# Chunk inverses of a gated delta rule by 32x32 tiles instead of 64x64, with a regrouped mean, a reordered gate and row stage, and an earlier head norm

## Chip, cores and metric

The kernel runs on one core of a Trainium2 chip, in one launch. The metric is device microseconds of that core for one execution.

## What is computed

Two transformer blocks on one sequence of 256 tokens and width 2048, all in float32. The first is a conformer convolution and a squared-ReLU MLP; the second a mixer of 8 heads of gated delta rule and 8 heads of block attention (MoBA), cross attention, and a convolutional FFN. The change lies in the layer norm of the conformer and in the mixer. Of the delta rule, cut to what matters (C = 64 tokens a chunk):

```python
G = jnp.cumsum(g, axis=-1)
decay = jnp.exp(jnp.where(tri_incl, G[..., :, None] - G[..., None, :], NEG))
A = jnp.where(tri_strict, jnp.einsum('bhnid,bhnjd->bhnij', kb, k) * decay, 0.0)
T = lax.linalg.triangular_solve(eye + A, ..., left_side=True, lower=True)   # (I + A)^-1, 64x64
u = jnp.einsum('bhnij,bhnjd->bhnid', T, v * beta[..., None])
w = jnp.einsum('bhnij,bhnjd->bhnid', T, kb * jnp.exp(G)[..., None])
```

## The kernel before, in words

**Layout.** Features lie on the 128 partitions, tokens (T = 256, two tiles TT of 128) on the free axis. A weight product takes 4 chunks of 512 columns; its weights come in slots of 256 rows (512 KB) through four raw buffers. ACT rounds a slot to w_hi (`act_hi`, L491), the vector engine (DVE) or, for every second slot in the mixer, POOL makes w_lo (L498, L506), and TensorE (PE) multiplies hi by hi, hi by lo and lo by hi: `pe_product`, 24 matmuls of 256 columns a slot, at L539. The conformer's first products and those of the memory are plain float32 (`pe_plain_product`, L561 and L564).

**Order.** Each engine's program is written out by hand. Everything that is not a weight product is a generator that does a piece and yields; `Threads.step()` is called after each slot on each engine and runs every live generator once, in the order in which they were started (`start_first` puts one ahead of the others). So "one step later" is one slot later. On PE the step stands behind the slot's matmuls, on ACT behind its `act_hi` and on DVE behind its `dve_lo`, four slots ahead. Small results go through a ring of four PSUM banks.

**Conformer.** `add_to_mean` (L932) sums the convolved features over partitions with a matrix of ones (L936), two tiles of 256 columns for each of eight blocks; ACT scales it (L1070), DVE centres (L1217), ACT squares, DVE adds, PE sums for the variance (L961), beside the product "values" (L561). Then comes the product cc_out, which needs the normed operand block by block.

**Gates.** `pe_gates`, `act_gates` and `dve_gates` (L1415, L1469, L1517) start at the second block of the input projection: token column, the 16 rows of b and a (L1437, whose low weights DVE makes at L1521), turned (L1446, from ACT's copy at L1484), the log decay g (DVE L1537), and its sums in a chunk (L1456 to L1464). Beside them run the convolution's taps (DVE L2325) and silus (ACT L2238).

**Delta rule.** `side_work` starts `pe_delta`, `act_delta`, `dve_delta` and `pool_delta` at step 22, for four heads (group 0), then for the other four, 29 steps each. Sums of squares of q and k in column strips (L1582), turned (L1589); their logs (ACT L1747 and L1748) and unit factors (L1751); DVE L1850 to L1856 make half_log and three factors and L1863 adds half_log on the diagonal of g by column; PE L1596 sums that into rows, DVE L1869 makes the log of the decay. Then kk and qk (L1603, L1607), A (DVE L1880), its transposes (L1614).

The inverse of I + A doubles its blocks: `inv` and its transpose `u` start as the identity less the first subdiagonal (level 1, `first` in `dve_delta`), and for each level n from 2 to 6 (`LEVELS`) `off` is the part of A turned between the two halves of each block of 2^n, y = off times inv (PE L1634), inv -= u y and u -= y u (PE L1644, L1648; DVE L1898 to L1905). Both token tiles, four heads and the two chunks (`HALVES`, 64 rows each) make 16 matmuls of 64x64 by 64 columns for each. POOL masks `off` (L1991), ACT copies y (L1789). PE does y in one step and both updates in the next.

**MoBA.** Behind the delta rule `in_turn` runs four heads with up to three at a time, then `norm`: `dve_moba_norm` (L2134 to L2141), `act_moba_norm`, and PE's transposes (L2008 in `pe_turn`).

## Time and profile before

| | us |
|---|---|
| runs shown: median (lowest to highest) of 3 | 2437.91 (2435.99 to 2446.38) |
| the profiled execution's own time | 2435.58 |
| its span in the trace | 2433.9 |
| TensorE busy | 2403.1 |
| DVE busy | 1660.3 |
| ACT busy | 1129.2 |
| POOL busy | 254.0 |
| mean granted clock of TensorE, share of full speed | 0.995 |

The span runs from the first to the last instruction; the execution's own time adds 1.7 us around it. PE's busy time counts overlapping matmuls once, and a matmul's end is modelled, so neighbours overlap. An idle stretch of an engine is put down to what came last before its next instruction.

### The profile page before, as it was taken

The page shows a single profiled execution, that of the slowest core. Times are in us where ns is not written, and L with a number is a line of the kernel's source. Part 1 is how long each engine was busy: PE and PEld are TensorE (multiplying, and loading weights), DVE is VectorE, ACT ScalarE, POOL GpSimd, SP SyncE. Part 2 cuts the span into 40 slices and gives each one's busy share as a digit, 9 for nine tenths or more (in the row PEclk, how much of TensorE's full clock was granted, in tenths as well). Part 3 has the DMA queues.
Part 4 walks back from the last instruction along what each step waited for, and adds up shares of the span by engine and source line. Part 5 has one row for each costly group of instructions (what it writes and reads, how often), then busy time and mean ns, then how long its engine had stood idle before and what let it go on. Part 6 is the DMA issues. An engine that isn't in the chain of part 4 may idle for free.

```text
span 2433.9 us, 37736 instructions
## 1 busy us (share of the span) xinstructions
PE 2403.1 (99%) x15408; PEld 2139.0 (88%) x15408; DVE 1660.3 (68%) x2284; ACT 1129.2 (46%) x1517; POOL 254.0 (10%) x125
## 2 busy tenths in 40 slices
PE   9999999999999999999999999999999999999998
PEld 8888799888888888889997998998888888888886
DVE  5998756666666666678776544368776767667677
ACT  4000445544544544564636456556443444444444
POOL 0000000000000000002442533430000101000000
PEclk9999999999999999999999999999999999999999
DMA  7446456666666656555444455455666666666663
GB/s 251 152 143 208 141 184 190 191 189 192 190 190 191 190 182 197 190 184 150 139 114 122 123 156 156 156 186 159 192 187 193 186 193 186 193 188 192 189 191 129
DMA packets 379754, 428.10 MB, mean 176 GB/s; under 512 B 16536, under 2 KB 328128, under 8 KB 379584
## 3 DMA queue, kind: packets, MB, share of 16 engines
q1 hardware_dynamic: 374464, 421.58, 56.0%
q10 hardware_dynamic: 5120, 4.12, 0.6%
q8 instruction: 123, 2.02, 0.4%
q14 instruction: 47, 0.39, 0.1%
HBM read 423.54 MB, written 3.67 MB: 176 GB/s over the span
## 4 chain that ended last, share of the span: by engine, by line
PE 93%; DVE 3%; ACT 2%; issue 1%; DMA 1%; SPq 0%; ACTq 0%; DVEq 0%
PE product L590 39%; PE product L592 20%; PE product L539 19%; PE product L564 10%; PE product L561 1%; ACT w_hi L491 1%; DMA w_raw<-in_cc_w_in 1%; DVE w_lo L498 0%; DVE x_residual L647 0%; PE small L1634 0%; PE small L1648 0%; DVE heads L2325 0%; ACT h_operand L813 0%; DVE scratch L723 0%; PE small L1644 0%
## 5 line engine op out<-in xcount | busy, mean ns | idle before, releaser
L491 ACT ACTIVATE w_hi<-w_raw 128x1024 fp32r<-128x1024 f32 x708 | 747.5, 1058 | 816.6 <-PE product L592 574.7
L498 DVE TENSOR_TENSOR w_lo<-w_raw,w_hi 128x1024 fp32r<-128x1024 f32 x640 | 798.0, 1249 | 480.9 <-ACT w_hi L491 480.4
L590 PE MATMUL product<-h_operand,w_hi 128*128 128x512 f32 x2496 | 867.6, 393 | 1.1 <-DVE x_residual L794 1.1
L592 PE MATMUL product<-h_operand,w_lo 128*128 128x256 f32 x2496 | 694.9, 278 | 0.0
L590 PEld LDWEIGHTS product<-h_operand,w_hi 128*128 128x128 f32 x2496 | 467.5, 187 | 107.3 <-DVE x_residual L794 1.4
L592 PEld LDWEIGHTS product<-h_operand,w_lo 128*128 128x128 f32 x2496 | 470.1, 188 | 0.1
L590 PE MATMUL product<-mlp_hidden,w_hi 128*128 128x512 f32 x1024 | 355.3, 394 | 0.0
L506 POOL TENSOR_TENSOR w_lo<-w_raw,w_hi 128x1024 fp32r<-128x1024 f32 x68 | 172.1, 2531 | 1399.2 <-ACT w_hi L491 1399.2
L592 PE MATMUL product<-mlp_hidden,w_lo 128*128 128x256 f32 x1024 | 283.6, 277 | 0.0
L590 PE MATMUL product<-mid_operand,w_hi 128*128 128x512 f32 x704 | 244.3, 390 | 0.0
L539 PE MATMUL product<-h_operand,w_hi 128*128 128x256 f32 x1280 | 240.7, 289 | 0.3 <-DVE w_lo L498 0.3
L590 PEld LDWEIGHTS product<-mlp_hidden,w_hi 128*128 128x128 f32 x1024 | 192.0, 188 | 44.5
L564 PE MATMUL product<-h_plain,w_raw 128*128 128x256 f32 x1024 | 222.8, 379 | 0.8 <-DMA w_raw<-in_cc_w_in 0.8
L564 PEld LDWEIGHTS product<-h_plain,w_raw 128*128 128x128 f32 x1024 | 194.2, 190 | 28.5 <-DMA w_raw<-in_cc_w_in 1.6
L539 PEld LDWEIGHTS product<-h_operand,w_hi 128*128 128x128 f32 x1280 | 201.5, 194 | 4.5 <-issue 1.6
L592 PE MATMUL product<-mid_operand,w_lo 128*128 128x256 f32 x704 | 198.5, 282 | 0.0
L592 PEld LDWEIGHTS product<-mlp_hidden,w_lo 128*128 128x128 f32 x1024 | 192.3, 188 | 0.0
L1142 DVE SCALAR_TENSOR_TENSOR conv_out<-glu,feature_columns,conv_out 128x256 f32<-128x256 f32 x480 | 190.8, 476 | 0.0
L539 PE MATMUL product<-h_operand,w_lo 128*128 128x256 f32 x640 | 182.2, 285 | 0.0
L647 DVE TENSOR_TENSOR x_residual<-x_residual,product 128x512 f32<-128x512 f32 x224 | 153.8, 686 | 41.0 <-PE product L592 37.1
L590 PEld LDWEIGHTS product<-mid_operand,w_hi 128*128 128x128 f32 x704 | 132.1, 188 | 27.8
L592 PEld LDWEIGHTS product<-mid_operand,w_lo 128*128 128x128 f32 x704 | 133.1, 189 | 0.0
(320 smaller groups left out, 2492.8 us busy)
## 6 DMA issues: line engine op xcount, KB each, us to landing
w_raw<-in_mlp_w SPq DMA_DIRECT2D x256, 512.0 KB, 3.7
w_raw<-in_w_in SPq DMA_DIRECT2D x112, 512.0 KB, 3.8
w_raw<-in_w_gate SPq DMA_DIRECT2D x88, 512.0 KB, 3.6
w_raw<-in_w_up SPq DMA_DIRECT2D x88, 512.0 KB, 4.0
w_raw<-in_w_down SPq DMA_DIRECT2D x88, 512.0 KB, 3.4
w_raw<-in_cc_w_in SPq DMA_DIRECT2D x128, 256.0 KB, 2.9
w_raw<-in_w_out SPq DMA_DIRECT2D x32, 512.0 KB, 4.1
w_raw<-in_cc_w_out SPq DMA_DIRECT2D x28, 512.0 KB, 4.6
```

The costliest lines, as they stand in the source:

```text
L491: act.activation(k.w_hi[i % SPLIT], raw_of(k, i), ACT.Copy).then_inc(*k.act_done.mark("w_hi", i))
L498: dve.tensor_tensor(k.w_lo[i % SPLIT], raw_of(k, i), k.w_hi[i % SPLIT].bitcast(F32), ALU.subtract).then_inc(*k.dve_done.mark("w_lo", i))
L506: pool.tensor_tensor(k.w_lo[i % SPLIT], k.w_raw[i % RAW], k.w_hi[i % SPLIT].bitcast(F32), ALU.subtract).then_inc(*k.pool_done.mark("w_lo", i))
L539: done = pe.matmul(out, stationary, moving, start=first and opens, stop=final, skip_group_check=True)
L561: done = pe.matmul(psum[:, part * COLS:(part + 1) * COLS], x[:, kt, cut(part)], w[:, kk, :], start=first, stop=final, skip_group_check=True)
L564: done = pe.matmul(psum[:, part * T:(part + 1) * T], w[:, kk, cut(part)], x[:, kt, :], start=first and part % 2 == 0, stop=final, skip_gro ...
L590: pe.matmul(out, hi[:, kk, n], x.both[:, kt].rearrange("p a t -> p (a t)"), start=s == 0 and kk == 0, stop=False, skip_group_check=True)
L592: done = pe.matmul(out[:, 0:T], lo[:, kk, n], x.hi[:, kt, :], start=False, stop=last and kk == WIDE_K - 1, skip_group_check=True)
L647: dve.tensor_tensor(x, x, row, ALU.add).then_inc(*k.dve_done.mark("added", *key, half))
L1142: dve.scalar_tensor_tensor(out=out, in0=tap, scalar=w, in1=out, op0=ALU.mult, op1=ALU.add).then_inc(*k.dve_done.mark("tap", t, b, j))
```

## The change

The masks for the levels become 32 columns wide, seven of them packed into two tiles, the same in each block of 32 rows; `half_identity` is new. Matmuls of the inverse at levels 2 to 5 run on the four diagonal 32x32 blocks (`BLOCKS`), `inv` and `u` of both token tiles lie side by side in one buffer of 512 columns, and each level has one y and one step for both token tiles. Level 6 takes the single block below the diagonal of each chunk: y from "a across", and only `u` is completed, into a zeroed full-width buffer. The transposes of A become 32 plain matmuls with the identity and 16 for the crossing blocks. The mean is summed in four column strips at once and once more over the strips; the mean's matmul (`mean`) and the variance come one step later. The gates run first in each step on ACT and DVE, and the sums of g come one step later on PE, ACT and DVE. `half_log` goes: L1863 now takes the log itself with `half_identity`, and stands ahead of the three factors. ACT takes a logarithm of a constant one step ahead of the logs. `in_turn` hands over to `norm(1)` in the step in which the last head ends. Not shown: `by_block(bank)` views a bank as [side, token tile, head, 32 columns], `in_all(mask, n)` repeats a mask n times, and the waits for "step" in place of "u step".

```diff
...
-MASKS = ["identity", "ones", "cumsum", "same_chunk", "causal_neg", "merge1"] + [f"merge{n}_t" for n in range(1, 7)]
+BLOCK = 32
+MASKS = ["identity", "ones", "cumsum", "same_chunk", "causal_neg", "blocks_1", "blocks_2", "half_identity"]
+BLOCK_MASKS = ["identity", "merge1"] + [f"merge{n}_t" for n in range(1, 6)]
...
+        "half_identity": (i == j) * 0.5,
...
-    for n in range(1, 7):
+    i, j = i[:BLOCK], j[:, :BLOCK]
+    blocks = [i == j]
+    for n in range(1, 6):
...
+        blocks += [m, m.T] if n == 1 else [m.T]
+    blocks = np.concatenate(blocks + [np.zeros((BLOCK, BLOCK), bool)], axis=1).astype(np.float32)
+    for n in range(2):
+        out[f"blocks_{n + 1}"] = np.tile(blocks[:, n * P:(n + 1) * P], (P // BLOCK, 1))
...
+        self.inv_u = by_block(flat(0)[:, 0:CT * P])
+        self.y = by_block(flat(0)[:, CT * P:CT * P + CT * P // 2])
...
-        off = self.sq_buf[0].rearrange("p k t -> p (k t)").rearrange("p (t h n) -> p t h n", t=TT, h=CT)
-        self.off = [off[:, t] for t in range(TT)]
+        off = self.sq_buf[0].rearrange("p k t -> p (k t)")
+        self.a_blocks, self.off = by_block(off[:, 0:CT * P]), by_block(off[:, CT * P:CT * P + CT * P // 2])
...
     def add_to_mean(b):
         bank = k.bank.at("mean")
         pe.wait_ge(*k.dve_done.at("u", b))
-        for t in range(b * PT, (b + 1) * PT):
-            done = pe.matmul(bank[:, 0:T], k.m("ones"), k.u[:, t, :], start=t == 0, stop=t == KT - 1)
-        if b == D // PAIR - 1:
-            done.then_inc(*k.pe_done.mark("mean"))
+        pe.wait_ge(*k.dve_done.at("u", b + 1))
+        for n in range(CT):
+            t, rows = b * PT + n, slice(n * STRIP, (n + 1) * STRIP)
+            done = pe.matmul(bank[rows, 0:T], k.m("ones")[:, 0:STRIP], k.u[:, t, :], start=b == 0, stop=b == D // PAIR - 2)
+        if b == D // PAIR - 2:
+            done.then_inc(*k.pe_done.mark("strips of mean"))
...
-        if b >= 3:
-            add_to_mean(b - 3)
+        if b in (4, 6):
+            add_to_mean(b - 4)
     def sums_of_layer_norm():
-        yield from idle(2)
+        yield from idle(3)
...
-        for b in range(D // PAIR - 3, D // PAIR - 1):
-            add_to_mean(b)
+        add_to_mean(D // PAIR - 4)
...
-    add_to_mean(D // PAIR - 1)
+    add_to_mean(D // PAIR - 2)
+
+    def mean():
+        pe.wait_ge(*k.act_done.at("strips of mean"))
+        pe.matmul(k.bank.at("mean")[:, T:2 * T], k.m("ones"), k.mean, start=True, stop=True).then_inc(*k.pe_done.mark("mean"))
+        yield
+    k.pe_beside.start(mean())
     k.pe_beside.start(sums_of_layer_norm())
...
+    act.wait_ge(*k.pe_done.at("strips of mean"))
+    act.activation(k.mean, k.bank.at("mean")[:, 0:T], ACT.Copy).then_inc(*k.act_done.mark("strips of mean"))
     act.wait_ge(*k.pe_done.at("mean"))
-    act.activation(k.mean, k.bank.at("mean")[:, 0:T], ACT.Copy, scale=1.0 / D).then_inc(*k.act_done.mark("mean"))
+    act.activation(k.mean, k.bank.at("mean")[:, T:2 * T], ACT.Copy, scale=1.0 / (STRIP * D)).then_inc(*k.act_done.mark("mean"))
...
     yield
+    yield
     bank, free = k.bank.take("sums of g")
...
     act.activation(ab, ab, ACT.Ln, bias=k.m("ones")[:, 0:1]).then_inc(*k.act_done.mark("softplus log"))
+    yield
     yield
...
     yield
+    yield
     bank = k.bank.at("sums of g")
...
+    in_blocks = [(t, h, r) for t in range(TT) for h in heads for r in BLOCKS]
+    pairs = [(BLOCKS[0], BLOCKS[1]), (BLOCKS[2], BLOCKS[3])]
+    in_pairs = [(t, h, *pair) for t in range(TT) for h in heads for pair in pairs]
...
-        bank = open_bank("a turned", g, t)
-        pe.wait_ge(*k.dve_done.at("a", g, t))
-        for h in heads:
-            done = pe.transpose(bank[:, cut(h)], k.a[t][:, h, :], k.m("identity"))
-        done.then_inc(*k.pe_done.mark("a turned", g, t))
+        if t:
+            bank = by_block(open_bank("a turned", g))
+            pe.wait_ge(*k.dve_done.at("a", g, 0))
+            pe.wait_ge(*k.dve_done.at("a", g, 1))
+            for j, h, r in in_blocks:
+                done = pe.matmul(bank[r, 0, j, h, :], k.a[j][r, h, r], k.m("identity")[r, r], start=True, stop=True)
+            done.then_inc(*k.pe_done.mark("a turned", g))
+            bank = by_block(open_bank("a across", g))
+            for j, h, first, second in in_pairs:
+                done = pe.matmul(bank[first, 1, j, h, :], k.a[j][second, h, first], k.m("identity")[second, second], start=True,
+                                 stop=True)
+            done.then_inc(*k.pe_done.mark("a across", g))
...
-        for t in range(TT):
-            bank = open_bank("y", g, n, t)
-            pe.wait_ge(*k.pool_done.at("off", g, n, t))
-            pe.wait_ge(*k.dve_done.at("inv", g, n - 1, t))
-            for h, r in in_halves:
-                done = pe.matmul(by_head(bank)[r, h, r], k.off[t][r, h, r], k.decay[t][r, h, r], start=True, stop=True)
-            done.then_inc(*k.pe_done.mark("y", g, n, t))
-        yield
-        for t in range(TT):
-            u, y = k.u_t[t], k.a[t]
-            pe.wait_ge(*k.act_done.at("y", g, n, t))
-            pe.wait_ge(*k.dve_done.at("u", g, n - 1, t))
-            if n < 6:
-                bank = open_bank("inv step", g, n, t)
-                for h, r in in_halves:
-                    done = pe.matmul(by_head(bank)[r, h, r], u[r, h, r], y[r, h, r], start=True, stop=True)
-                done.then_inc(*k.pe_done.mark("inv step", g, n, t))
-            bank = open_bank("u step", g, n, t)
-            for h, r in in_halves:
-                done = pe.matmul(by_head(bank)[r, h, r], y[r, h, r], u[r, h, r], start=True, stop=True)
-            done.then_inc(*k.pe_done.mark("u step", g, n, t))
+        bank = by_block(open_bank("y", g, n))
+        pe.wait_ge(*k.dve_done.at("inv", g, n - 1))
+        if n < 6:
+            pe.wait_ge(*k.pool_done.at("off", g, n))
+            for t, h, r in in_blocks:
+                done = pe.matmul(bank[r, 0, t, h, :], k.off[r, 0, t, h, :], inv_u[r, 0, t, h, :], start=True, stop=True)
+        else:
+            pe.wait_ge(*k.act_done.at("a across", g))
+            for t, h, first, second in in_pairs:
+                done = pe.matmul(bank[second, 0, t, h, :], k.a_blocks[first, 1, t, h, :], inv_u[first, 0, t, h, :], start=True,
+                                 stop=True)
+        done.then_inc(*k.pe_done.mark("y", g, n))
+        yield
+        bank = by_block(open_bank("step", g, n))
+        pe.wait_ge(*k.act_done.at("y", g, n))
+        pe.wait_ge(*k.dve_done.at("u", g, n - 1))
+        if n < 6:
+            for t, h, r in in_blocks:
+                pe.matmul(bank[r, 0, t, h, :], inv_u[r, 1, t, h, :], y[r, t, h, :], start=True, stop=True)
+            for t, h, r in in_blocks:
+                done = pe.matmul(bank[r, 1, t, h, :], y[r, t, h, :], inv_u[r, 1, t, h, :], start=True, stop=True)
+        else:
+            for t, h, first, second in in_pairs:
+                done = pe.matmul(bank[first, 1, t, h, :], y[second, t, h, :], k.u_t[t][second, h, second], start=True, stop=True)
+        done.then_inc(*k.pe_done.mark("step", g, n))
...
+    act.activation(k.eps[:, 3:4], k.eps[:, 2:3], ACT.Ln).then_inc(*k.act_done.mark("table of logarithms", g))
...
+        if t:
+            act.wait_ge(*k.pe_done.at("a turned", g))
+            act.activation(k.a_blocks[:, 0], by_block(k.bank.at("a turned", g))[:, 0], ACT.Copy).then_inc(
+                *k.act_done.mark("a turned", g))
+            k.bank.give(("a turned", g), k.act_done)
+            act.wait_ge(*k.pe_done.at("a across", g))
...
-        for t in range(TT):
-            act.wait_ge(*k.pe_done.at("y", g, n, t))
-            if n > 2:
...
+        act.wait_ge(*k.pe_done.at("y", g, n))
+        if n > 2:
+            act.wait_ge(*k.pe_done.at("step", g, n - 1))
+        act.activation(k.y, by_block(k.bank.at("y", g, n))[:, 0:1], ACT.Copy).then_inc(*k.act_done.mark("y", g, n))
...
-    dve.tensor_scalar(k.half_log[:, :, hs], k.logs[:, 1, :, hs], 0.5, None, ALU.mult).then_inc(*k.dve_done.mark("half log", g))
...
+    for t in range(TT):
+        dve.wait_ge(*k.act_done.at("g by column", g, t))
+        for h in heads:
+            c = g * CT + h
+            u = k.u_t[t][:, h, :]
+            done = dve.scalar_tensor_tensor(out=u, in0=k.m("half_identity"), scalar=k.logs[:, 1, t, c:c + 1], in1=u, op0=ALU.mult,
+                                            op1=ALU.add)
+        done.then_inc(*k.dve_done.mark("logs by column", g, t))
...
-    unit_q, unit_k = k.unit[:, 0, :, hs], k.unit[:, 1, :, hs]
...
-    for t in range(TT):
-        dve.wait_ge(*k.act_done.at("g by column", g, t))
-        for h in heads:
...
-            done = dve.scalar_tensor_tensor(out=u, in0=k.m("identity"), scalar=k.half_log[:, t, c:c + 1], in1=u, op0=ALU.mult,
-                                            op1=ALU.add)
-        done.then_inc(*k.dve_done.mark("logs by column", g, t))
...
+    dve.wait_ge(*k.dve_done.at("qk", g, 1))
+    for r in BLOCKS:
+        mask = k.block_mask("merge1")[r].unsqueeze(1).unsqueeze(1).broadcast_to([BLOCK, TT, CT, BLOCK])
+        dve.tensor_tensor(inv[r], a[r, :, :, r], mask, ALU.mult).then_inc(*k.dve_done.mark("one below", "inv", g))
+    yield
+    yield
+    dve.wait_ge(*k.act_done.at("a turned", g))
+    dve.tensor_tensor(flat(u), flat(k.a_blocks[:, 0]), in_all(k.block_mask("merge1_t"), TT * CT), ALU.mult).then_inc(
+        *k.dve_done.mark("one below", "u", g))
+    dve.wait_ge(*k.dve_done.at("one below", "u", g))
+    both = k.inv_u.rearrange("p s t h n -> p (s t h) n")
+    dve.scalar_tensor_tensor(out=both, in0=both, scalar=-1.0, in1=in_all(k.block_mask("identity"), 2 * TT * CT), op0=ALU.mult,
+                             op1=ALU.add).then_inc(*k.dve_done.mark("u", g, 1))
...
-        for t in range(TT):
...
-            if n < 6:
...
-                dve.tensor_tensor(inv, inv, by_head(k.bank.at("inv step", g, n, t)), ALU.subtract).then_inc(
...
-            for r in HALVES:
-                dve.tensor_tensor(u[r, :, r], u[r, :, r], by_head(k.bank.at("u step", g, n, t))[r, :, r], ALU.subtract).then_inc(
...
+        if n < 5:
+            dve.tensor_tensor(k.inv_u, k.inv_u, bank, ALU.subtract).then_inc(*k.dve_done.mark("u", g, n))
+            k.dve_done.note("inv", g, n)
+        elif n == 5:
+            dve.tensor_tensor(inv, inv, bank[:, 0], ALU.subtract).then_inc(*k.dve_done.mark("inv", g, n))
+            dve.wait_ge(*k.pool_done.at("u zeros", g))
+            for r in BLOCKS:
+                dve.tensor_tensor(u_full[r, :, :, r], u[r], bank[r, 1], ALU.subtract).then_inc(*k.dve_done.mark("u", g, n))
+        else:
+            for first, second in ((BLOCKS[0], BLOCKS[1]), (BLOCKS[2], BLOCKS[3])):
+                dve.tensor_scalar(u_full[first, :, :, second], bank[first, 1], -1.0, None, ALU.mult).then_inc(
...
-        for t in range(TT):
-            pool.wait_ge(*k.act_done.at("a turned", g, t))
+        if n == 2:
+            pool.wait_ge(*k.pe_done.at("rows", g, TT - 1))
+            pool.memset(k.work[:, 3], 0.0).then_inc(*k.pool_done.mark("u zeros", g))
+            pool.wait_ge(*k.act_done.at("a turned", g))
+        if n < 6:
             if n > 2:
...
-            pool.tensor_tensor(k.off[t], k.a_t[t], four(k.m(f"merge{n}_t")), ALU.mult).then_inc(*k.pool_done.mark("off", g, n, t))
...
+            pool.tensor_tensor(flat(k.off[:, 0]), flat(k.a_blocks[:, 0]), in_all(k.block_mask(f"merge{n}_t"), TT * CT),
+                               ALU.mult).then_inc(*k.pool_done.mark("off", g, n))
...
-def in_turn(heads, depth):
...
-        yield
+        if waiting or live or not then:
+            yield
+    if then:
+        yield from then
...
-    yield from counted(in_turn([head(h) for h in range(CT, NM)], 3))
-    yield from counted(norm(1))
+    yield from counted(in_turn([head(h) for h in range(CT, NM)], 3, norm(1)))
...
-                k.act_beside.start(act_gates(k, act))
+                k.act_beside.start_first(act_gates(k, act))
...
-                k.dve_beside.start(dve_gates(k, dve))
+                k.dve_beside.start_first(dve_gates(k, dve))
...
```

## Rows read from the trace of the kernel before

**Rows 1.** The page, part 1: TensorE's busy time, share of the span, instructions

```profile
PE 2403.1 (99%) x15408; PEld 2139.0 (88%) x15408; DVE 1660.3 (68%) x2284; ACT 1129.2 (46%) x1517; POOL 254.0 (10%) x125
```

**Rows 2.** TensorE's waits by releaser: us in total, times, longest

```profile
PE small L1596 <- ACT heads L2247: 3.7, 1, 3.7
PE small L2008 <- DVE heads L2141: 3.1, 1, 3.1
PE small L1596 <- DVE delta_work L1863: 3.1, 2, 2.7
PE small L1437 <- ACT token_column L1480: 1.4, 1, 1.4
...
PE small L1446 <- ACT ba_rows L1484: 1.1, 1, 1.1
PE small L1456 <- DVE log_decay L1537: 1.0, 1, 1.0
...
PE small L1634 <- DVE delta_work L1905: 0.6, 1, 0.6
```

**Rows 3.** TensorE in order of time, a y batch and a step batch: start, us

```profile
1251.21 0.40 PE L539 MATMUL product<-h_operand,w_hi 128*128 128x256 f32 x2
1251.45 0.28 PE L539 MATMUL product<-h_operand,w_lo 128*128 128x256 f32 x1
1251.66 1.15 PE L1634 MATMUL small<-delta_work,squares 64*64 64x64 f32 x32
1252.74 0.50 PE L539 MATMUL product<-h_operand,w_hi 128*128 128x256 f32 x2
...
1217.92 0.28 PE L539 MATMUL product<-h_operand,w_lo 128*128 128x256 f32 x1
...
1220.14 0.50 PE L539 MATMUL product<-h_operand,w_hi 128*128 128x256 f32 x2
```

**Rows 4.** TensorE in order of time: the column strips, the first four and all

```profile
1176.93 0.42 PE L1582 MATMUL small<-delta_work,masks 128*32 128x256 f32 x4
...
1176.93 1.07 PE L1582 MATMUL small<-delta_work,masks 128*32 128x256 f32 x16
```

**Rows 5.** Groups of TensorE's instructions by form: busy us, mean ns

```profile
L936 PE MATMUL small<-conv_out,masks 128*128 128x256 f32 x32 | 8.0, 379 | 0.0
...
L1614 PE MATMUL small<-masks,delta_work 128*128 128x128 f32 x16 | 2.4, 272 | 0.0
```

**Rows 6.** TensorE in order of time: the values product behind the variance

```profile
275.35 17.33 PE L561 MATMUL product<-w_raw,mem_scaled 128*128 128x512 f32 x40
```

**Rows 7.** DVE and ACT in order of time, the gates

```profile
1126.37 3.80 DVE L2325 SCALAR_TENSOR_TENSOR heads<-conv_pad,feature_columns,heads 128x256 f32<-128x256 f32 x4
1130.10 0.41 DVE L1521 TENSOR_TENSOR w_ba_lo<-w_ba,w_ba_hi 128x256 fp32r<-128x256 f32 x1
...
1153.24 0.18 DVE L1537 SCALAR_TENSOR_TENSOR log_decay<-gate_small,a_log 128x16 f32<-128x16 f32 x1 [0.47 <-DVE gate_small L1534]
...
1142.95 0.36 ACT L1484 ACTIVATE ba_rows<-small 16x256 f32<-16x256 f32 x1
```

**Rows 8.** ACT and DVE in order of time, ahead of the row matmuls of group 0

```profile
1182.24 1.28 ACT L1747 ACT_TABLE_LOAD   x1
...
1184.06 0.65 DVE L1850 TENSOR_SCALAR half_log<-logs 128x8 f32<-128x8 f32 x1 [3.59 <-ACT logs L1748]
...
1185.80 2.18 DVE L1863 SCALAR_TENSOR_TENSOR delta_work<-masks,half_log,delta_work 128x128 f32<-128x128 f32 x8
```

**Rows 9.** Stretches: length, busy us by engine, granted clock, DMA share, GB/s

```profile
1155.15:1158.55 3.40, 3.40 (x16) 3.40 (x17) 3.40 (x4) 0.00 (x0) 1.74 (x1) 0.50 0.00 0
1189.30:1192.70 3.40, 3.40 (x18) 3.40 (x17) 3.40 (x7) 1.36 (x5) 0.00 (x0) 0.50 0.22 39
1319.00:1325.80 6.80, 5.83 (x17) 3.60 (x18) 4.29 (x11) 4.91 (x14) 0.00 (x0) 0.50 0.34 97
1534.00:1537.40 3.40, 3.40 (x13) 2.83 (x12) 0.55 (x1) 3.00 (x4) 1.60 (x1) 0.50 0.16 47
```

More of the change, by code:

```diff
@@ L316, in buffers @@
             self.dt_bias, self.a_log = sb("dt_bias", [P, NG]), sb("a_log", [P, NG])
[L317 to L318 removed]
+            self.beta, self.g, self.cum, self.grown, self.k_decay, self.beta_unit, self.beta_decay = (
+                sb(n, [P, TT, NG]) for n in ("beta", "log_decay", "cum", "grown", "k_decay", "beta_unit", "beta_decay"))
             self.logs, self.unit, self.o_small = (sb(n, [P, 2, TT, NG]) for n in ("logs", "unit", "o_small"))
@@ L1555 @@
 LEVELS = range(2, 7)
+BLOCKS = [slice(i * BLOCK, (i + 1) * BLOCK) for i in range(P // BLOCK)]
 HALVES = [slice(0, CHUNK), slice(CHUNK, P)]
@@ L1762, in act_delta @@
     for t in range(TT):
-        act.wait_ge(*k.pe_done.at("a turned", g, t))
-        act.activation(k.a_t[t], by_head(k.bank.at("a turned", g, t)), ACT.Copy).then_inc(*k.act_done.mark("a turned", g, t))
-        k.bank.give(("a turned", g, t), k.act_done)
+        if t:
[4 more added lines that the diff above has]
+            act.wait_ge(*k.pe_done.at("a across", g))
+            act.activation(k.a_blocks[:, 1], by_block(k.bank.at("a across", g))[:, 1], ACT.Copy).then_inc(
+                *k.act_done.mark("a across", g))
+            k.bank.give(("a across", g), k.act_done)
         act.wait_ge(*k.pe_done.at("qk turned", g, t))
@@ L1837, in dve_delta @@
     hs = slice(g * CT, (g + 1) * CT)
-    def first(t, src, mask, out, name):
-        dve.wait_ge(*k.dve_done.at("qk", g, t))
-        dve.tensor_tensor(out[t], src[t], four(k.m(mask)), ALU.mult).then_inc(*k.dve_done.mark("one below", name, g, t))
-        dve.wait_ge(*k.dve_done.at("one below", name, g, t))
-        dve.scalar_tensor_tensor(out=out[t], in0=out[t], scalar=-1.0, in1=four(k.m("identity")), op0=ALU.mult, op1=ALU.add).then_inc(
-            *k.dve_done.mark(name, g, 1, t))
     yield
@@ L1886, in dve_delta @@
         k.bank.give(("qk", g, t), k.dve_done)
-        if t:
-            first(0, k.a, "merge1", k.decay, "inv")
         yield
-    first(1, k.a, "merge1", k.decay, "inv")
+    inv, u = (k.inv_u[:, n] for n in range(2))
+    flat = lambda x: x.rearrange("p t h n -> p (t h) n")
+    a, u_full = k.work[:, 1], k.work[:, 3]
+    dve.wait_ge(*k.dve_done.at("qk", g, 1))
+    for r in BLOCKS:
+        mask = k.block_mask("merge1")[r].unsqueeze(1).unsqueeze(1).broadcast_to([BLOCK, TT, CT, BLOCK])
+        dve.tensor_tensor(inv[r], a[r, :, :, r], mask, ALU.mult).then_inc(*k.dve_done.mark("one below", "inv", g))
     yield
-    dve.wait_ge(*k.act_done.at("a turned", g, 0))
-    first(0, k.a_t, "merge1_t", k.u_t, "u")
     yield
-    dve.wait_ge(*k.act_done.at("a turned", g, 1))
-    first(1, k.a_t, "merge1_t", k.u_t, "u")
+    dve.wait_ge(*k.act_done.at("a turned", g))
[5 more added lines that the diff above has]
+                             op1=ALU.add).then_inc(*k.dve_done.mark("u", g, 1))
+    k.dve_done.note("inv", g, 1)
     yield
@@ L2146, in dve_moba_norm, with in_turn @@
     yield
-def in_turn(heads, depth):
+def in_turn(heads, depth, then=None):
     waiting, live = list(heads), []
```

47 lines of the change are left out of this document (22 added, 25 removed).

## The prediction

> **What bounds the kernel now.** The first page says it: TensorE is busy 99% of the span [rows 1]. So I price only two things: what TensorE executes itself, and where it stands idle. The list of TensorE's waits is short, and its seven largest rows of the mixer all lie in the code that is changed [rows 2]: 3.7 and 3.1 us ahead of L1596, 3.1 ahead of L2008, 1.4, 1.1 and 1.0 in the gates, 0.6 in the inverse. Next come the durations. A plain product in float32 or a small matmul runs as two records here, so 16 matmuls are 32 records; transposes of 128x128 run as one. For a stretch of side work between products I don't use busy time, which counts overlapping tails, but the distance from the last product record ahead of it to the first behind it, less 0.12 us for one product record (two of them from 1251.21 to 1251.45 [rows 3]).
>
> **The inverses, per batch, now.** A batch "y" (both token tiles, four heads, two halves, 32 records) takes 1252.74 - 1251.45 - 0.12 = 1.17 us; a batch "inverse step and u step" (64 records) takes 2.22 - 0.12 = 2.10 [rows 3]. The 32 more records cost 0.93. The halves lie on different rows and columns of the array, so records go in twos: 16 turns of 0.058 us. What is left of a batch, 1.17 - 0.93 = 0.24, is fixed (going into small tiles and out again). A group of four heads has five y, four double steps and one single u step at level 6: 80 + 128 + 16 = 224 turns and 10 batches, 13.0 + 2.4 = 15.4 us. Two groups: 30.8 us.
>
> **After.** The matmuls become 32x32 by 32 columns and there are twice as many or more: at levels 2 to 5, y has 64 records and the step 128. Four diagonal blocks share neither rows nor columns. That four tiles can go together, a row shows: of the column strips of L1582, four records fit in 0.42 us although one lasts 0.40, so four start within 0.02 us [rows 4]. Its 16 records are four turns; (1.07 - 0.40) / 3 = 0.22 us a turn of 256 columns. From 0.22 at 256 columns and 0.058 at 64, a turn costs 0.005 + 0.00083 per column, which gives 0.032 at 32 columns. Turns at levels 2 to 5: 16 + 32 each. At level 6 the off-diagonal blocks go two at a time: 16 and 16. The number of turns is again 224 in 10 batches: 7.2 + 2.4 = 9.6 us a group, 19.2 in all. **Saved: 11.6 us.** The turn of 0.032 is shown by no row. Below, it is bounded by four starts in 0.02, say 0.026 a turn (2.7 us more saved); above, by a pace that belongs to the record and not to the turn: 0.93 / 32 = 0.029 us for each of 2 x 832 = 1664 records, 48.3 + 4.8 = 53.1 us, a loss of 22.3. I take 0.032 because the rows at 64 and at 256 columns both have the array's columns as limit, and tiles ran side by side in both.
>
> A rule speaks against this size of tile. The Trainium skill, TensorE: Matmul & The Clock Gate, section "Wait — 56ns, not 53.3ns?", has matmuls never start closer than about 25 ns to one another however few their columns. The four starts of L1582 disagree for a group of four; whether it holds for a long row of them no trace here shows. By that figure, as an estimate, the batches would take 1664 x 0.025 + 4.8 = 46.4 us, 15.6 more than now.
>
> **Turning a.** Sixteen transposes of whole tiles (L1614, 2.4 us with tails, some 1.8 without [rows 5]) go. In come, for each group, 32 diagonal and 16 crossing transposes as plain matmuls, 64 + 32 records in 16 + 16 turns, in one batch with its fixed part: 1.03 + 0.24 = 1.3, or 2.5 in all. **Costs 0.7 us** (between 0 and 3, by the bounds of the turn).
>
> **The wait inside the inverse**, 0.6 us for the vector engine's L1905 [rows 2], should go: y gets one subtraction of 512 elements in place of six. POOL masks one tile of 256 elements a level, not two of 512, and ACT copies half as much; the new memset on POOL has the steps up to level 5. Behind POOL's wait for "a turned" its next w_lo is queued, as now. Nothing of this is on the path. **Saves 0.6.**
>
> **Mean of the layer norm.** 32 records of ones by 256 columns in seven batches: 8.0 us with tails [rows 5], at 0.22 each 7.0. After: four batches of four strips, two turns each, 4 x (0.44 + 0.24) = 2.7, and the final sum of the strips, 0.44, so 3.2 in all. **Saves 3.8.** The added wait is in ACT: it copies the strips, then waits for the second sum, which comes one slot of the values product later, some 3.5 us. Behind it queue the centring, the squares and the variance. The variance moves one slot too, so TensorE meets it without a wait, or one under half a microsecond. After the variance there are still 17.33 us of the values product [rows 6], 14 after the move, and then cc_out needs the vectors block by block: that covers the rest of the norm. Without that cover the 3.5 us would be paid in full.
>
> **Gates.** The 1.4 us ahead of L1437 are put down to ACT's token column, which that matmul doesn't read; what it waits for in the code is the vector engine's w_ba_lo (1130.10 [rows 7]). This stands behind 3.8 us of filter taps; first in turn, it comes 3.7 us sooner. The 1.1 us ahead of L1446 end with ACT's L1484 at 1142.95, which stands behind a silu of a whole tile with its table load, 1.28 us for the load alone [rows 8]; first in turn it comes at least that much sooner. The 1.0 us ahead of L1456 is for log_decay at 1153.24 [rows 7]; TensorE now comes one slot, 24 product records of 0.12 or 2.9 us, later. ACT and the vector engine move with it, and the silu that is passed has a slot or more to spare. **Saves 3.5.**
>
> **Rows.** At L1596 TensorE waits for L1863, whose start at 1185.80 follows half_log, then unit (a table load behind the logs) and three factors. After, L1863 starts where L1850 starts, 1184.06: 1.7 us earlier, in each group: **3.4 of the 6.8 us saved.** The early load of the logarithm's table moves 1.28 us (1182.24 [rows 8]) to ahead of the slot's w_hi, which ends just before that load starts; both stand ahead of the logs either way: I give it nothing. What the w_hi loses, 1.3 us, is less than the slot that it has. The head norm starts one step earlier on all engines, chain and TensorE alike, so the 3.1 us ahead of L2008 stay: nothing. Both keep a gain or loss of up to 1 us.
>
> **Clock.** Four times in the mixer the granted clock falls to half (1.2 for 2.4 GHz), each time behind such idleness: 3.4 us at 0.50 behind the gates, 3.4 and 6.8 behind the rows, 3.4 behind the head norm's wait [rows 9]. Each 3.4 us costs 1.7. Without the gates' waits the first should not come: 1.7. With half of the rows' waits left I count one more gone of three: 1.7. The last stays. **Saves 3.4**, between 0 and 8.5.
>
> **Sum.** 11.6 - 0.7 + 0.6 + 3.8 + 3.5 + 3.4 + 3.4 = 25.6 us. From the profiled run's 2435.6 that is 2410.0; the median shown is 2.3 above that run, so **2412.3**. What a measurement of this kernel can tell from no change is about 0.5%, 12 us.
>
> **Rivals.**
> *Pace by the record (slower).* Side by side ends where the array is fed: each record takes 0.029 us as now, however small. Then the inverses cost 22.3 more, not 11.6 less, with 14.0 of the rest: 2446. The place is the step batches, 128 records in a row. It decides from 0.024 us a record on: (30.8 + 14.0 - 4.8) / 1664. For it: no row shows a pace under 0.029 for long. Against it: 0.058 for two is the time that 64 columns need by the slope of the rows at 256, so columns set it. Chance 0.15 for any pace by the record above that point. (The 25 ns of the Trainium skill's page TensorE: Matmul & The Clock Gate, put into the same sum, would give 2439 as an estimate.)
> *The waits stay.* TensorE comes to each point earlier, and the vector engine and ACT are no faster in their products' work; the waits come back at the rows, and the clock falls as often. Then 11.6 - 0.7 + 3.8 is left of the sum, with a third of the gates and rows: 17.0, so 2421. For it: the side engines run close behind in the mixer, and L1863 alone still follows TensorE's arrival by a microsecond. Against: in the gates each named releaser moves by more than its wait. Chance 0.17.
> *The forecast* has the other 0.68, with its own range 2405 to 2420.
>
> **How the numbers follow.** At the low end 0.026 a turn (2.7) and no clock drop left (5.1) give 2404.5, and 1.5 for the early table and the head norm 2403. At the high end the waits' case and a turn of 0.04 (448 x 0.008 = 3.6) give 2424.5, and the 2.4 us that the runs shown lie apart from run to run 2427. So 2403 to 2427. Left out are the paces by the record and the worst of the waits. Faster by over 0.5% (below 2425.7): 0.68 and nearly all of 0.17, less some: 0.82. Within: the paces by the record up to 0.031 and a rest: 0.14. Slower (above 2450): a pace over 0.031 a record, 0.04.
>
> **What would show it.** Right: the step batch of a level goes from 2.10 to about 1.27 us and y from 1.17 to 0.75; no wait in the gates; some 1.3 and 2.2 us left ahead of the row matmuls; mean under 3.3. Wrong: a step batch over 3 us, four tiles' records starting 0.025 or more apart, a wait ahead of y or of the variance, or as many stretches at half clock as now.

## The result and the profile after

The changed kernel takes 2430.25 us (median of 12 runs, 2428.05 to 2443.25), the kernel before 2437.18 beside it; the ratio is 0.9976, 95% interval 0.9964 to 0.9987. Forecast were 2412.3, in a range of 2403 to 2427, and 25.6 us saved; the two profiled runs stand 6.4 us apart (2435.58 and 2429.19). The rest of this document looks for the 19 us between the 25.6 forecast and these 6.4.

TensorE's waits, by releaser: us in total, times, longest. Compare [rows 2]:

```profile
PE small L1634 <- ACT heads L2310: 3.9, 1, 3.9
PE small L1634 <- DVE delta_work L1905: 3.3, 1, 3.3
PE small L2069 <- DVE heads L2202: 2.9, 1, 2.9
PE product L553 <- DVE w_lo L512: 1.3, 2, 1.0
PE small L2107 <- DVE moba_small L2160: 1.3, 1, 1.3
...
PE small L1693 <- issue: 1.0, 1, 1.0
PE small L1695 <- issue: 0.9, 2, 0.8
...
PE small L1680 <- issue: 0.4, 1, 0.4
PE small L1634 <- DVE k_decay L1910: 0.4, 1, 0.4
```

The gates' three waits are gone, as forecast. The two ahead of the rows (L1634, before L1596) are not: 7.6 us with the 0.4 for L1910, before 6.8. New are a longer wait for w_lo (1.3 for 0.3), one ahead of L2107, and "issue": in those rows the profile shows nothing of another engine that TensorE waits for.

A step batch in TensorE's order of time, the first of group 0. ACT's copy of y holds it up by 0.33 us; inside it nothing does:

```profile
1213.78 0.71 PE L1693 MATMUL small<-delta_work 32*32 32x32 f32 x62 [0.33 <-ACT delta_work L1845]
...
1214.35 0.71 PE L1695 MATMUL small<-delta_work 32*32 32x32 f32 x62
1214.99 0.50 PE L553 MATMUL product<-h_operand,w_hi 128*128 128x256 f32 x2
```

128 records of 32x32 start within 1.09 us, 8.5 ns apart, 0.034 us for a turn of four. The forecast's turn was 0.032, and the batches that nothing disturbs take 1.31 us (forecast 1.27) and y 0.77 (0.75). The rule of 25 ns between matmuls, which the prediction weighed (Trainium skill, TensorE: Matmul & The Clock Gate, section "Wait — 56ns, not 53.3ns?"), does not bind matmuls that lie on different 32x32 tiles of the array: by this trace they start at a third of that distance.

One of the "issue" rows is no gap inside a batch. The y of level 3 in group 0 starts 0.45 us late, 0.09 us behind the end of the subtraction L1960 of the vector engine, for which the code waits:

```profile
1217.79 0.68 DVE L1960 TENSOR_TENSOR delta_work<-delta_work,small 128x512 f32<-128x512 f32 x1
...
1218.56 0.74 PE L1680 MATMUL small<-delta_work,squares 32*32 32x32 f32 x64 [0.45 <-issue]
```

The first step batch in the other group:

```profile
1341.12 0.72 PE L1693 MATMUL small<-delta_work 32*32 32x32 f32 x62
...
1341.69 0.63 PE L1695 MATMUL small<-delta_work 32*32 32x32 f32 x52
1343.09 0.28 PE L1695 MATMUL small<-delta_work 32*32 32x32 f32 x10 [0.77 <-issue]
```

Ten records before its end it stops for 0.96 us between two starts. Five of the 16 batches of levels 2 to 5 have such a gap, 2.9 us in all.

Groups by form (busy us, mean ns of one), the changed kernel's and then the same two of the kernel before:

```profile
L604 PE MATMUL product<-mid_operand,w_hi 128*128 128x512 f32 x704 | 248.9, 397 | 0.0
...
L553 PE MATMUL product<-conv_hi,w_hi 128*128 128x256 f32 x256 | 72.8, 285 | 0.0
```

```profile
L590 PE MATMUL product<-mid_operand,w_hi 128*128 128x512 f32 x704 | 244.3, 390 | 0.0
...
L539 PE MATMUL product<-conv_hi,w_hi 128*128 128x256 f32 x256 | 71.7, 280 | 0.0
```

Nothing in the code of these products changed, and each record takes 5 to 7 ns more. Matmuls overlap, so I go on with the distance from one start to the next, which is what a record costs. Set against each other start by start, the changed kernel's lead over the kernel before is 12.0 us at 1539 us and 6.0 at the end. Most of it is lost evenly in the products over mid_operand, 0.83 us in each of 256 records. The mean distances (ns):

```
                      before  after  records
mid_operand wide       228.4  234.5     704
mid_operand,w_hi 256   116.7  118.3     635
mid_operand,w_lo 256   117.8  118.6    1022   -> 6.1 us
conv_lo,w_hi           118.3  123.0     256
conv_hi,w_hi           117.0  120.0     255
conv_hi,w_lo           115.9  117.0     256   -> 2.3 us
mlp_hidden wide        231.7  231.7    1024
```

And the rows. POOL, then DVE, in order of time ahead of the row matmuls of group 0, to be set beside [rows 8]:

```profile
1179.18 2.34 POOL L520 TENSOR_TENSOR w_lo<-w_raw,w_hi 128x1024 fp32r<-128x1024 f32 x1 [6.26 <-ACT w_hi L505]
...
1179.51 4.00 DVE L1905 SCALAR_TENSOR_TENSOR delta_work<-masks,logs,delta_work 128x128 f32<-128x128 f32 x8 [3.38 <-ACT logs L1799]
```

L1905 starts right behind the logs, as forecast, and takes 4.00 us for eight operations where L1863 took 2.18. What is slow is the first one; the line's own view gives shortest, median and longest in ns:

```profile
L1905 DVE SCALAR_TENSOR_TENSOR delta_work<-masks,logs,delta_work x16: 337/338/2168, 1179.5 to 1311.6; 128x128 f32<-128x128 f32 x16
```

It begins 0.33 us behind POOL's w_lo and ends 0.16 behind that one's end. The trace of before held the sign: L1850, eight elements, took 0.65 us from 1184.06 [rows 8], where its neighbours of the same size take 0.17. It too lay under POOL's w_lo, which ended at 1184.69:

```profile
1182.30 2.39 POOL L506 TENSOR_TENSOR w_lo<-w_raw,w_hi 128x1024 fp32r<-128x1024 f32 x1 [4.53 <-ACT w_hi L491]
```

The granted clock falls twice in the mixer, both times behind the row matmuls. The stretches, in the form of [rows 9]:

```profile
1184.46:1187.87 3.41, 3.41 (x18) 3.41 (x18) 3.41 (x7) 0.73 (x3) 0.00 (x0) 0.50 0.15 22
1310.75:1317.58 6.83, 6.58 (x19) 4.16 (x20) 3.86 (x11) 4.94 (x14) 0.00 (x0) 0.50 0.52 143
```

### The profile page after: what moved, and what is told of

Same layout as the page of the kernel before. It is cut to its first block, busy times and chain, and to the rows that moved or that the text cites. A ratio compares the mean times of both kernels' runs of the same rounds, so it can differ in the third digit from the quotient of the medians.

```text
span 2427.9 us, 39495 instructions
## 1 busy us (share of the span) xinstructions
PE 2396.2 (99%) x16354; PEld 2125.2 (88%) x16354; DVE 1630.4 (67%) x2242; ACT 1121.8 (46%) x1510; POOL 230.1 (9%) x115
## 4 chain that ended last, share of the span: by engine, by line
PE 93%; DVE 3%; ACT 3%; issue 1%; DMA 0%; SPq 0%; ACTq 0%; DVEq 0%
PE product L604 39%; PE product L606 20%; PE product L553 18%; PE product L578 10%; PE product L575 1%; DVE w_lo L512 1%; ACT w_hi L505 1%; DVE heads L2388 1%; DVE x_residual L661 0%; ACT h_operand L827 0%; DVE scratch L737 0%; PE small L1745 0%; PE small L1720 0%; PE small L1460 0%; PE small L2114 0%
```

## The experiments

All ratios are to the kernel before, with 95% intervals. Numbers 1 to 4, 5 to 8 and 9 to 11 each share one set of runs of the kernel before.

**1. The addresses.** The change cuts the masks from 12 tiles to 8, and half_log goes: mid_operand moves from byte 194208 of a partition to 192096, and all behind the masks with it.

```diff
         self.mask = self.sbuf("masks", [P, len(MASKS), P])
+        self.sbuf("filler", [P, 512])
...
-            self.beta, self.g, self.cum, self.grown, self.k_decay, self.beta_unit, self.beta_decay = (
+            self.beta, self.g, self.cum, self.grown, self.k_decay, self.beta_unit, self.beta_decay, self.filler_2 = (
...
```

> The changed kernel with 2048 unused bytes behind the masks and 64 where half_log was, so that every buffer behind them has the address that it had before the change. Theory of addresses: the change cut the masks from 12 tiles to 8, and in its trace the distance from one product record to the next grew in the groups whose operand moved (mid_operand wide 228.4 to 234.5 ns x 709, its 256-column records 116.7 to 118.3 x 635 and 117.8 to 118.6 x 1022, conv_lo 118.3 to 123.0, conv_hi 117.0 to 120.0 and 115.9 to 117.0, x 256 each), 8.4 us in all. Then all these distances come back and the time is about 2422, 8 below the changed kernel. Rival: the slower records come from something else that the change moved in time (transfers, the vector engine's writes). Then the distances stay and the time stays at 2430.

2424.01 us, 0.9940 (0.9925 to 0.9956). mid_operand's records are back at 228.4, 117.2 and 117.6 ns, conv_lo's at 118.4. Unused bytes make the changed kernel some 6 us faster by the medians, and this interval lies clear of that of the change. In its profile both products came back, 6.0 and 2.3 us, and the gaps in the inverses took back 1.0 (4.0 for 2.9).

**2 and 3. Sixty-four bytes.** The second hunk alone, in the changed kernel (mid_operand at 192160), and the like in the kernel before (194272, one more tile of 64 bytes beside half_log).

> The changed kernel with only the 64 bytes: mid_operand and what lies ahead of it behind the small gate tiles move by 64, conv_hi and conv_lo stay. If what counts for mid_operand is its place within 128 bytes, its records go back to 228 and 117 ns and 5 to 6 us are won (2424 to 2425), while conv stays at 123 and 120. If it is the place within 4096 bytes, 2048 of which are still missing, nothing is won. If addresses don't matter at all, nothing changes either.

> The kernel before with 64 unused bytes among the small gate tiles: nothing else of the change. mid_operand lies 64 bytes further. If the place within 128 bytes counts, its wide records rise from 228 to about 234 ns and the kernel gets slower by 4 to 6 us (2442) with none of the change's code in it. If not, it stays at 2437 and its records at 228.

The first gives 2426.03, 0.9946 (0.9929 to 0.9963), with mid_operand at 228.4, 116.7 and 118.0. The second gives 2443.46, 1.0023 (1.0013 to 1.0032), with 232.4, 119.5 and 118.9, which makes 5.7 us over all its records: the kernel before gets slower by 6 us with nothing of the change in it. The group of the second:

```profile
L590 PE MATMUL product<-mid_operand,w_hi 128*128 128x512 f32 x704 | 246.8, 393 | 0.0
```

The weight tiles and h_operand lie where they did in all these kernels; what moves with mid_operand are tiles of the mixer. So mid_operand is quick at 32 past a multiple of 128 bytes (194208, 192160) and slow at 96 past one (192096, 194272). But conv_lo's pace moved as well, to 118.4 and 124.0, and its address is one that these edits don't touch. For conv, then, the address is not the cause.

**4. Without the early table** (the changed kernel less ACT's `act.activation(k.eps[:, 3:4], ...)`).

> The changed kernel without ACT's early load of the logarithm's table. Theory of the collision: the first of the eight operations of L1905 takes 2.17 us where the others take 0.34, because it starts at 1179.51, 0.33 us after POOL's w_lo (1179.18, 2.34 long), and gets nowhere before that ends. The early table puts w_hi, and with it POOL's w_lo, 1.3 us later and so right under L1905. Without it POOL's w_lo starts 1.3 us sooner, the first operation of L1905 takes about 1 us, and TensorE waits some 1.1 us less in each group: 2 us won, more if the clock falls less. Rival: the table load is what it says, a saving, and L1905's first operation is long for a reason of its own (its operand, the new mask tile): then L1905 starts 1.3 us later and takes as long, and 2.6 us are lost.

2428.53, 0.9971 (0.9953 to 0.9990): the time alone tells nothing. The profile does: the first operation of the line that was L1905 takes 0.78 and 0.76 us for 2.17, and TensorE's waits ahead of the rows are 5.0 us in all for 7.6. The operation is not slow by itself, and the early table load makes the rows wait 2.6 us longer. The 2 us that were expected of this don't show in the time.

**5. The changed kernel again.**

> The changed kernel once more, unaltered. The runs with 64 bytes more or less moved the pace of the conv product's records too (conv_lo 118.3 and 124.0 ns), although no operand of that product had another address. If the pace is a property of the program, it is 123.0 for conv_lo and 234.5 for mid_operand's wide records again, and the time 2430. If it is drawn anew with each loading of a program, they come out near 118.4 and 228.4 here or in the spread of the times (2422 to 2424).

2433.68, 0.9994 (0.9983 to 1.0005). mid_operand is at 234.5, 118.3 and 118.6, to the tenth what it was; conv_lo at 124.0 (before 123.0). conv_lo's records take 118.3 to 118.4 ns in six of the eleven profiles of this section and 121.9 to 124.0 in five. This run and number 7 have all buffers at the same addresses and fall on either side (124.0, 118.3). So the addresses of the operands alone don't decide it, though the paces go together: with mid_operand at 32 past a multiple of 128 conv_lo was quick in all six profiles, elsewhere in one of seven (the first two included). Whether the program or the launch decides is open, and 2.3 us of a difference between two profiles can't be put down to the edit between them.

A third pace changed between the two profiles of this one kernel. The wide records of h_operand, whose address no edit here moves, are 230.0 ns apart in the first and 236.6 in the second from 1860 to 1930 us, and 230.0 and 231.5 in the products ahead of these, 2.3 us over the whole kernel. Such a change needs no edit at all. This run's median stands 3 us above the first measurement, its profile 5.9 above the first profile: besides the 2.3, TensorE's gaps are 3.8 us for 2.9, and the clock falls four times in the mixer, 17.1 us in all, where the first profile had two falls and 10.2. Mid_operand's pace is the one that followed the address in all thirteen profiles.

**6. Aligned** (32 unused bytes ahead of conv_lo and 32 ahead of delta_work: mid_operand at 192128, a multiple of 128).

> The changed kernel with 32 unused bytes ahead of conv_lo and 32 ahead of delta_work and mid_operand. Only these two operands of products lie at 32 past a multiple of 64 bytes, and only their products show two paces; h_operand and mlp_hidden lie on a multiple of 64 and never moved (231.7 and 115.0 for mlp_hidden in both kernels). Theory of the odd 32 bytes: on a multiple of 64 both go at the good pace (a wide and a 256 record of mid_operand together 347 ns as for h_operand, not 353; conv_lo 118) and the time is 2422. Rival, 2048 bytes or the place of something else: they stay at 123 and 353 and the time at 2430.

2428.69, 0.9968 (0.9955 to 0.9981). mid_operand's wide and 256-column records take 231.6 + 116.6 = 348.2 ns a pair, against 346.2 at 32 past and 353.1 and 351.3 at 96 past. But its other 256-column records are slow (119.9 for 116.7), and over all its records it loses 3.0 us against 32 past, where 96 past lost 5.7 and 6.1. So a multiple of 128 wins back half. The theory held for the pair, half held for mid_operand as a whole, and missed for conv_lo (121.9), and the 2422 expected did not come.

**7. POOL waits.**

```diff
 def pool_delta(k, pool, g):
-    yield from idle(7)
+    yield
+    pool.wait_ge(*k.dve_done.at("logs by column", g, TT - 1))
+    yield from idle(6)
```

> The changed kernel, early table kept, but POOL waits for L1905's last operation before it takes up the w_lo of that slot. Theory of the collision: the first operation of L1905 takes 0.34 us and not 2.17, the vectors come 1.8 us sooner in each group, and TensorE's two waits ahead of the rows (3.3 + 3.9 us) shrink by 1.8 each: 3.6 us won, 1.7 or 3.4 more where the clock no longer falls. This is what the prediction expected of the rows. POOL's w_lo comes 2.5 us later, and TensorE needs it three slots later. Rival, that the operation is slow by itself: nothing changes in the rows, and w_lo is late for nothing.

2427.29, 0.9964 (0.9946 to 0.9982); the interval overlaps that of the change, so the case rests on the profile. The vector engine ahead of the rows of group 0:

```profile
1177.02 2.19 DVE L1905 SCALAR_TENSOR_TENSOR delta_work<-masks,logs,delta_work 128x128 f32<-128x128 f32 x8 [3.37 <-ACT logs L1799]
...
1179.32 2.36 DVE L1912 TENSOR_TENSOR beta_decay<-beta_unit,grown 128x8 f32<-128x8 f32 x1
```

Eight operations in 2.19 us. Now L1912, eight elements, lies under POOL's w_lo and takes 2.36 us, where nothing on the path needs it. The batches with the rows shrink from 5.20 to 3.35 us and from 6.38 to 4.08; 7.6 us of waits become 4.3. This agrees with the Trainium skill (SBUF — State Buffer, section "SBUF: two separate sides"): the vector engine and GpSimd share a pair of ports that one holds for a whole operation while the other is fully blocked.

**8. The blocks of instructions moved.**

```diff
+            if g == 0:
+                for j, h, r in in_blocks[:32]:
+                    done = pe.matmul(bank[r, 0, j, h, :], k.a[j][r, h, r], k.m("identity")[r, r], start=True, stop=True)
             done.then_inc(*k.pe_done.mark("a turned", g))
```

> The changed kernel with 32 of the first group's 32x32 turns of a written twice, which gives the same result and puts 128 instructions more into TensorE's stream, half of a 16 KB fetch. Theory of the fetch: the stalls inside the batches put down to issue (0.20 and 0.24 and 0.35 us in the first group, 0.96 and 1.18 in the second) come from the end of one 256-instruction block so soon behind the end of the one before that the next has not landed; each ended 1.3 to 1.5 us behind the landing of a fetch. Then they appear in other batches, each again 1.3 to 1.5 us behind a landing. Rival, operands or banks: they stay in the same five batches. The 64 records more cost 0.55 us, at 8.7 ns each.

2428.40, 0.9970 (0.9957 to 0.9983). Group 0 has no gap left (before three, 0.8 us); group 1 has four in other batches (0.61, 0.15, 0.24 and 0.36 us), 1.4 us in all. In all profiles of kernels with the new inverses every such gap of over 0.1 us, 44 in all, ends 1.2 to 1.6 us behind the landing of a fetch of instructions. And counted in TensorE's records, matmuls and weight loads, the gaps of a group lie 254, 510, 1018 or 1272 apart, that is one, two, four or five times some 254: they come at the ends of blocks. The queue of fetches is a line of the page, here of the changed kernel:

```profile
q8 instruction: 131, 2.15, 0.4%
```

Before there were 123 of them. TensorE got 946 more matmul records, each with its weight load, 1892 instructions for 8 more fetches of 16.4 KB, 236 to a fetch, and 16354 of each over the whole kernel make 250 to each of 131; a step batch has 128 records and loads, 256 instructions, and eats one fetch in 1.1 us. The Trainium skill (Runtime: NRT & Kernel Launch, section "Instruction fetch mechanics") has blocks of 256 instructions, as the count bears out, and calls their fetch hidden because instructions are dispatched more slowly than they arrive. These batches disagree: up to 2.1 us a gap. Why a gap ends over a microsecond behind the landing is open.

**9. Mean, gates and head norm alone** (those hunks of the change in the kernel before; inverses, turns, rows and masks as they were).

> The kernel before with the change's strips of the mean, its order of the gates and its head norm one step sooner; inverses, turns, rows, masks and addresses as before. The prediction's terms for these parts are 3.8 + 3.5 and 1.7 for the clock behind the gates: 2437 - 9 = 2428. The changed kernel's trace adds a wait for the vector engine's w_lo of 1.0 behind the gates: 2429, and mid_operand's wide records stay at 228.4 ns. The rest of the way from here to the kernel with the old addresses (2424.0) would then be what the inverses and rows are worth there, 5 us and not 14. Rival: these parts hold less than their traces say (2433), and the inverses more.

2427.80, 0.9965 (0.9952 to 0.9979), 7.7 us under the kernel before, where the forecast's terms (3.8, 3.5 and 1.7 for the clock) less the wait for w_lo (1.0) make 8.0. The 1.7 for the clock is not seen in the one profile, which was the slowest of the five runs: the fall behind the gates is gone, but one behind the rows is twice as long and the half-clock stretches sum to 17.1 us as before. This kernel is no slower than the whole change (0.9976 and 0.9994): what the inverses save in it, other things take back. From here to number 1 with the same addresses are 0.0025, 6 us (5 were expected), with intervals that overlap a little.

**10 and 11. Both repairs**, and both with number 8's shift.

> The changed kernel with both repairs: the addresses of before (2048 + 64 unused bytes) and POOL's w_lo held until L1905 has ended. If the two add up, 6.1 us (mid_operand's records) and 3.7 (the rows' waits, by the profile of the run with POOL waiting 5.20 to 3.35 and 6.38 to 4.08 us) come off the changed kernel's 2430 to 2434: 2420 to 2424, against 2437 before, and under both kernels. Rival: what the rows win is lost again at the next wait, and it stays at the 2424 of the run with addresses alone.

> The same with 32 turns of a written twice in the first group, 128 instructions more in TensorE's stream. In the run with these instructions alone the stalls inside the inverse's batches fell from 2.9 to 3.8 us to 1.4. If the place of the fetches is what sets them, they are near 1.4 here too and the time is 1.5 to 2 below the run without the shift, the 0.55 us for the 64 records counted. If it was chance, both runs agree within a microsecond.

2417.95, 0.9920 (0.9908 to 0.9933), and 2415.33, 0.9914 (0.9901 to 0.9926). The repairs add up (2420 to 2424 were expected of the first), and both kernels beat the one before and the change. The conv product is quick in both (118.4), which is 2.3 us of the gain. Gaps are 3.1 us in the first and 1.1 in the second. The largest waits left in the second, by releaser:

```profile
PE small L1635 <- DVE delta_work L1909: 3.4, 2, 2.1
PE small L2075 <- DVE heads L2208: 2.9, 1, 2.9
...
```

What the shift is worth is not shown by the times, as the intervals overlap. The two profiled runs are 3.8 us apart, and the gaps are 2.0 of it. The rest need not be the shift's: the first of the two pays 1.5 us ahead of L2110 (L2107 in the changed kernel) and the second does not, and behind the gap at 1334.67 the first has a stretch of 3.4 us at half clock, which the second has not. Against this the 64 records more cost some 0.5.

## Why the prediction was wrong, by its own steps

The batches of the two first traces, less 0.12 us each as in the prediction:

```
term                forecast  measured
levels and their wait  -12.2      -8.6   (-11.5 without the gaps of 2.9; waits of 0.8 are in it)
turning a               +0.7      +0.9
mean                    -3.8      -3.8
gates                   -3.5      -4.0   (and w_lo late behind them, +1.0)
rows                    -3.4      +0.7
clock                   -3.4      -3.4   (nothing in the second profile)
head norm                0        -0.6
ahead of L2107           0        +1.5
mid_operand              0        +6.1
conv                     0        +2.3   (cause open)
```

Measured at 2430.25, the kernel lies 3.3 us above the upper end of the range, 2427. The prediction gave a gain or loss of under 0.5% a chance of 0.14, mainly for paces by the record; the gain was that small, and no pace by the record was the reason.

- **Levels: the turns were right in mechanism and size**, 0.034 for 0.032. Missing was the supply of instructions: the prediction asked how fast the array takes small matmuls and not how fast their instructions come, and that cost 2.9 us. There is no pace by the record: 8.5 ns where 24 would have decided.
- **The wait in the levels failed.** "Nothing of this is on the path" was to save 0.6. Instead of the 0.6 for L1905 TensorE waits 0.33 for ACT's copy of y and 0.45 for the vector engine's L1960, both at the start of group 0.
- **Mean and gates: the savings came**, by the traces and by number 9. The mean's two sides were both read too low, and the errors cancel: its batches took 7.6 us and not 7.0, and take 3.8 where the sign named was under 3.3. The taps that the gates now pass reach the next w_lo 1 us late; the prediction had given the silu "a slot or more to spare" and named nothing for the taps.
- **Rows: a step that failed by its reason.** "L1863 starts where L1850 starts" came true and was worth nothing, since the start was under POOL's w_lo. The early table, taken as nothing, moves w_hi and so POOL's w_lo 1.3 us later, right onto L1905. With POOL held in number 7 the two batches are 7.4 us together, 3.4 under the 10.8 of before: the forecast's size.
- **Clock: the forecast sum of 3.4 came in the first profile by luck, and not in the second.** The fall behind the gates is gone in all kernels with the new gates, as forecast. Of the rows' three units of 3.4 us at half clock one was to go and none did in either profile. The head norm's fall, which was to stay, is missing in the first profile and there in the second (1522.7 us), and a gap in the inverses added one at 1345.2. So the second profile has as much half clock as the kernel before, which the prediction had named as a sign of being wrong.
- **A transfer no longer hidden.** TensorE reaches L2107 some 11 us sooner; the DMA issued on ACT at 1424.93 is waited for by the vector engine until 1432.66, and TensorE pays 1.3 us. In the run before it landed 6.0 us behind its issue, here 7.7; numbers 4, 7, 8 and 11 show no such wait, while number 10 does. It was not looked into further.
- **Addresses: no step of the prediction at all.** It priced every instruction added and removed and took the others as unchanged. This is the largest single loss, 6.1 us.
- **The range's upper end** took 2.4 us for the spread from run to run; the runs shown in the table of before lie 10.4 apart (2435.99 to 2446.38).

The table's measured terms give -7.9 against -6.4 between the profiles; 1.5 us have no name; where a batch lies in a stretch at half clock its row and the clock's count the same time twice. "The waits stay" came nearest of the rivals (2421), but with the wrong waits: those of the gates went, and those of the rows grew. Three causes, 6.1 us for the addresses, 4.1 for the rows and some 3 for the supply of instructions, make up 13 of the missing 19; the first two and a part of the third are what runs 10 and 11 won back.

## What to carry to other kernels

A change that resizes a constant moves every buffer behind it: compare the mean ns of the product groups that the change doesn't touch before looking for lost time elsewhere, and pad one of them back. Take the comparison from more than one profile, as a pace can also change between two profiles of one kernel. Before moving a small vector operation to an earlier time, look at what GpSimd does then: an operation of eight elements that takes 0.65 us instead of 0.17 says that it was held. A batch of hundreds of tiny matmuls has two prices, the array's and the instruction stream's; spread them between long matmuls, or see where its gaps fall.

## What the runs showed of the hardware

Float32 matmul records of 32 columns on four 32x32 tiles of the array start 8.5 ns apart. The distance of float32r matmul records depends on where their operand lies in its partition: a pair (512 and 256 columns) of mid_operand takes 346.2 ns at 32 past a multiple of 128 bytes, 348.2 at a multiple, 351.3 and 353.1 at 96 past; over all its 2368 records the last three lose 3.0, 5.7 and 6.1 us. Why, and why the two at 96 differ, stays open. A second spread, 118.3 or 121.9 to 124.0 ns in the conv product, comes without a change of its operands' addresses, and h_operand's wide records were 230.0 ns apart in one profile and 236.6 in another of the same kernel. A fetch of 16.4 KB of instructions lands 0.9 to 1.4 us after it begins in the stretch of the inverses (up to 2.1 elsewhere), and a gap that waits for it ends 1.2 to 1.6 us behind that.
